# k and v of the first four tiles formed tile by tile in the score banks, a new table of orders and loads, and the pooled half of the output products first

### What is the reference?

```python
D_MODEL, SEQ, HEAD_DIM, N_KV_HEADS, Q_PER_KV, WINDOW, BLOCK = 1024, 16384, 64, 2, 4, 128, 128
POOL_WINDOWS = (2, 4, 8, 16)

def banded_attention(q, k, v, rel_bias, sink):
    ...
    s = jnp.einsum('bnqkgd,bnskd->bnkgqs', qb, kw).astype(jnp.float32) * scale
    ...
    s = jnp.where(valid[None, :, None, None], s + bias[None, None], NEG)
    m = jnp.maximum(jnp.max(s, axis=-1, keepdims=True), sk)
    p = jnp.exp(s - m)
    p = p / (jnp.sum(p, axis=-1, keepdims=True) + jnp.exp(sk - m))
    o = jnp.einsum('bnkgqs,bnskd->bnqkgd', p.astype(v.dtype), vw)
    return o.reshape(B, S, N_Q_HEADS * HEAD_DIM)

def multiscale_pool(u, pool_w, pool_scale):
    ...
    y = jnp.einsum('bsgc,gcd->bsgd', y, pool_w.astype(jnp.float32)).reshape(B, S, D_POOL)
    return (y * pool_scale.astype(jnp.float32)).astype(u.dtype)

def reference(x, pre_norm_g, w_in, rel_bias, attn_sink, pool_w, pool_scale, w_out, post_norm_g):
    ...
    h = rmsnorm(x, pre_norm_g[l])
    proj = jnp.einsum('bsd,de->bse', h, w_in[l])
    q, k, v, g_a, u_p, g_p = jnp.split(proj, splits, axis=-1)
    a = banded_attention(q, k, v, rel_bias, attn_sink[l]) * jax.nn.silu(g_a)
    p = multiscale_pool(u_p, pool_w[l], pool_scale[l]) * jax.nn.silu(g_p)
    mixed = jnp.einsum('bse,ed->bsd', jnp.concatenate([a, p], axis=-1), w_out[l])
    x = x + rmsnorm(mixed, post_norm_g[l])
```

### What does the change do?

The core of the diff follows. The whole table `ORDER` is new; only its first and last lines are shown. The casts, the squares and the rest of each engine's operations are otherwise as they were.

```diff
 ORDER_TEXT = """
-xq.0 xr.0 xs.0 xq.1 xr.1 xs.1 warm.8.0 xt.0 xq.2 xr.2 xs.2 warm.8.1 xt.1 xq.3 xr.3 xs.3 warm.8.2 xt.2 warm.8.3 xt.3
-    cast.0 cast.1 xq.4 xr.4 k.0 xs.4 cast.2 v.0 xt.4 cast.3 qj.0 qj.1 cast.4 cast.5 qj.2 xq.5 xr.5 xs.5 qj.3 xq.6 xr.6 xs.6 q.0.0
-    xt.5 xq.7 xr.7 q.0.1 xs.7 q.0.2 q.0.3 xt.6 k.1 xq.8 xr.8 xs.8 bias xt.7 v.1 xq.9 xr.9 xt.8
-qk.0.0 xs.9 q.1.0
-qk.0.1 cast.6 q.1.1 pt.0.0
...
-qk.15.3 pv.15.0 ot.14 of.12 oh.13.1 pt.15.2 oi.14.0 oh.14.0 pv.15.1 pt.15.3 of.13 oi.14.1 oh.14.1 st.14 on.15 rs.13 pv.15.2
-    pv.15.3 ot.15 of.14 rs.14 sr.15 oh.15.0 of.15 oh.15.1 rs.15 st.15
+cast.0 xq.0 scr tab xr.0 warm.8.0 warm.8.1 xq.1 xs.0 xs.1 xr.1 xr.2 cast.1 xr.3 xr.4 xt.0 xt.1 kt.0 kt.1 xs.2 xs.3 xq.2 xq.3 xq.4 xq.5 xt.2 xt.3 xs.4
+    xt.4 bias kt.2 kt.3 cast.2 cast.3 qj.0 qj.1 v.0 qj.2 cast.4 cast.5 xs.5 qj.3 xr.5 k.0 zero q.0.0 q.0.1 xq.6
+qk.0.0
+qk.0.1 xt.5 pt.0.0 xs.6 pt.0.1 q.0.2 xq.7 q.0.3 xq.8 xr.6 xr.7
+qk.0.2 xr.8 xs.7 xq.9 k.1 v.1 xt.6 xs.8 xr.9
+qk.0.3 xt.7 xt.8 cast.6 cast.7 cast.8 cast.9 pt.0.2 xs.9 pv.0.0
...
+qk.15.3 ot.14 st.13 of.13 pv.15.0 rs.12 rs.13 oi.14.0 st.14 oi.14.1 oh.14.0 pt.15.2 pt.15.3 sr.14 oh.14.1 pv.15.1 pv.15.2 pv.15.3 on.15 oi.15.0 ot.15
+    of.14 of.15 oi.15.1 oh.15.0 rs.14 oh.15.1 st.15 rs.15 sr.15
...
+FRONT_TEXT = """
+early.0 slot.0 early.1 slot.1 slot.2 slot.3 slot.4 slot.5 early.2 early.3 early.4 bias.0 slot.6 early.5 bias.4 bias.1 bias.5 slot.7 slot.8 bias.2
+    bias.6 bias.3 bias.7 slot.9 early.6 early.7 early.8 poolw.0 early.9
+"""
...
     def bank(tok):
+        if tok in (("k", 0), ("v", 0)):
+            return sS[:, 0 if tok[0] == "k" else 1, :]
...
         def store(t):
+            if t == 15:
+                sp.wait_ge(sig["dve_res"], 2)
+                sp.dma_start(out=y_d[t * 128:(t + 1) * 128, 0:512], in_=os_[:, t % 2, 0:512]).then_inc(sig[f"os{t % 2}"], 16)
+                sp.wait_ge(sig["dve_res"], 3)
+                sp.dma_start(out=y_d[t * 128:(t + 1) * 128, 512:1024], in_=os_[:, t % 2, 512:1024]).then_inc(sig[f"oh{t % 2}"], 16)
+                return
...
-        for i in range(4):
-            load(i)
-        for i in range(2):
-            load_w_in(i, early[i], f"lw{i}")
-        load(4)
-        for i in range(2, 6):
-            load_w_in(i, early[i], f"lw{i}")
-        load(5)
+        for kind, i in FRONT:
...
-                if tok == ("xs", 2):
-                    sp.wait_ge(sig["scr"], 16)
-                    for h in (0, 4, 1, 5):
-                        load_bias(h)
-                if tok == ("xs", 3):
-                    for h in (2, 6, 3, 7):
-                        load_bias(h)
-                    for i in range(6, EARLY):
-                        load_w_in(i, early[i], f"lw{i}")
...
-            elif kind == "k":
+            elif kind == "kt":
+                e = tok[1]
+                cols = slice(e * 128, (e + 1) * 128)
+                pe.wait_ge(sig["dve_hT"], e + 1)
+                for dk in range(8):
+                    if dk % 4 == 0:
+                        wait_job(dk // 4)
+                    m = pe.matmul(bank(("k", 0))[:, cols], lhsT=Win_b[:, dk, 512:640], rhs=hT[:, dk, cols], start=(dk == 0), stop=(dk == 7))
+                if e == 3:
+                    m.then_inc(sig["pe_group"], 1)
+                for dk in range(8):
+                    m = pe.matmul(bank(("v", 0))[:, cols], lhsT=hT[:, dk, cols], rhs=Win_b[:, dk, 640:768], start=(dk == 0), stop=(dk == 7))
...
                 second = ("oi", t, half) in PLACE and kind == "oh"
                 tok = ("oh", t, half)
-                if half == 0:
+                if not second and half == 0:
+                    pe.wait_ge(sig["dve_post"], 4 * (s + 1))
+                if kind == "oh" and half == 0:
                     pe.wait_ge(sig["dve_cat"], t + 1)
-                    pe.wait_ge(sig["dve_post"], 4 * (s + 1))
...
-                for ek in range(4 if second else 0, 4 if kind == "oi" else 8):
-                    if t == 0 and half == 0:
-                        pe.wait_ge(sig["pool_wout"], ek + 1)
+                eks = (4, 5, 6, 7) if kind == "oi" else (0, 1, 2, 3) if second else (4, 5, 6, 7, 0, 1, 2, 3)
+                for ek in eks:
+                    if t == 0 and half == 0 and ek == 4:
+                        pe.wait_ge(sig["pool_wout"], 8)
...
+            elif kind == "zero":
+                dve.wait_ge(sig["act_k"], 2)
+                dve.memset(sS[:, 0, 0:1], 0.0).then_inc(sig["dve_zero"], 1)
+                dve.wait_ge(sig["act_v"], 1)
+                dve.memset(sS[:, 1, 384:385], 0.0).then_inc(sig["dve_zero"], 1)
...
             elif kind == "rs" and tok[1] in SHARED_RS:
                 t = tok[1]
+                if t == 15:
+                    landed(dve, tok)
+                    dve.wait_ge(sig[f"os{t % 2}"], 16 * (t // 2))
+                    dve.wait_ge(sig["pool_rstd2"], t + 1)
+                    for half in range(2):
+                        cols = slice(512 * half, 512 * half + 512)
+                        dve.wait_ge(sig["dve_out"], 2 * t + half + 1)
+                        dve.scalar_tensor_tensor(out=os_[:, t % 2, cols], in0=bank(("oh", t, half)), scalar=rstd2[:, t:t + 1], in1=slot(tok)[:, cols],
+                                                 op0=ALU.mult, op1=ALU.add).then_inc(sig["dve_res"], 1)
+                    continue
...
             elif kind == "of":
                 t = tok[1]
...
+                if t == 15:
+                    for half in range(2):
+                        dve.wait_ge(sig["act_sqo"], 2 * t + half + 1)
+                        dve.tensor_tensor(out=bank(("oh", t, half)), in0=bank(("oh", t, half)), in1=gpost[:, 512 * half:512 * half + 512], op=ALU.mult
+                                          ).then_inc(sig["dve_out"], 1)
+                    continue
...
-            elif kind == "rs":
+            elif kind == "rs" and tok[1] < 15:
```

More of the change, by code:

```diff
@@ L76 @@
[L76 to L134, removed]
@@ new lines @@
+qk.0.2 xr.8 xs.7 xq.9 k.1 v.1 xt.6 xs.8 xr.9
+qk.0.3 xt.7 xt.8 cast.6 cast.7 cast.8 cast.9 pt.0.2 xs.9 pv.0.0
+qk.1.0 pv.0.1 q.1.0 edge q.1.1 q.1.2 uh cast.10
+qk.1.1 u.0.0 pv.0.2 wa.0.0.0 pt.0.3
+qk.1.2 u.0.1 wout.0 yt.0.0 u.0.2 q.1.3 cast.11 wa.0.1.0 cast.12 wa.0.1.1 xt.9 cast.13 pt.1.0 wout.1
+qk.1.3 u.0.3 yt.0.1 pt.1.1 cast.14 cast.15 pv.0.3 k.2 cast.16 wa.0.2.0 wa.0.2.1 on.0 ga.0.0 wa.0.2.2
+qk.2.0 ga.0.1 pt.1.2 cast.17 gate.ga.0.0 gate.ga.0.1 yt.0.2 gate.ga.0.2 wout.2 wout.3 ga.0.2 ga.0.3 wa.0.3.0 wa.0.3.1 wa.0.3.2 pv.1.0
@@ new lines @@
+qk.2.1 gate.ga.0.3 ot.0 gp.0.0
+qk.2.2 pv.1.1 pt.1.3 pt.2.0 gp.0.1 gate.gp.0.0 pv.1.2 pt.2.1
+qk.2.3 u.1.0 wa.0.3.3 gate.gp.0.1 pv.1.3 yt.0.3 on.1 v.2 dt.3.0 dt.3.1 pt.2.2
+qk.3.0 pp.0.0 pp.0.1 yt.1.0 u.1.1 wout.4 post.0.0 uc.1 gp.0.2 pv.2.0 pv.2.1
+qk.3.1 pt.2.3 gate.gp.0.2 gate.gp.0.3 wa.1.0.0 wout.5 wout.6 post.0.1 wa.1.1.0 wa.1.1.1 gp.0.3 ga.1.0
+qk.3.2 ga.1.1 pv.2.2 pv.2.3 u.1.2 on.2 ot.1 gate.ga.1.0 yt.1.1 u.1.3 wa.1.2.0 wa.1.2.1 wa.1.2.2 post.0.2 xq.10
+qk.3.3 ot.2 post.0.3 xq.11 xq.12 xr.10 dt.3.2 pp.0.2 pv.3.0 dt.3.3 dt.4.0 yt.1.2 pp.0.3 ga.1.2 ga.1.3 post.1.0 gate.ga.1.1
@@ new lines @@
+qk.4.0 pv.3.1 pv.3.2 dt.4.1 gate.ga.1.2 gate.ga.1.3 gp.1.0 gate.gp.1.0 xs.10 dt.4.2 pv.3.3
+qk.4.1 wout.7 pp.1.0 oh.0.0 oh.0.1 xr.11 xr.12 xs.11 xs.12
+qk.4.2 dt.4.3 xt.10 sr.0 dt.5.0 wa.1.3.0 rs.0 on.3 gp.1.1 of.0
+qk.4.3 wa.1.3.1 oh.1.0 wa.1.3.2 wa.1.3.3 sr.1 dt.5.1 gate.gp.1.1 oh.1.1
+qk.5.0 xq.13 ot.3 pv.4.0 xt.11 gp.1.2
+qk.5.1 yt.1.3 gate.gp.1.2 of.1 pv.4.1 xr.13 xs.13 oh.2.0 oh.2.1 rs.1 post.1.1
+qk.5.2 pp.1.1 xt.12 st.0 st.1 gp.1.3 sr.2
+qk.5.3 gate.gp.1.3 pv.4.2 pv.4.3 q.2.0 q.2.1 on.4
@@ new lines @@
+qk.6.0 uc.2 oh.3.0 of.2 xt.13 dt.5.2 post.1.2 dt.5.3 xq.14 sr.3
+qk.6.1 pp.1.2 dt.6.0 dt.6.1 q.2.2 q.2.3 pv.5.0 post.1.3 st.2 oh.3.1 pv.5.1 pv.5.2
+qk.6.2 of.3 u.2.0
+qk.6.3 v.3 ot.4 rs.2 pp.1.3 rs.3 xr.14
+qk.7.0 on.5 pv.5.3 u.2.1 k.3
+qk.7.1 xq.15 u.2.2 yt.2.0 dt.6.2
+qk.7.2 dt.6.3 dt.7.0 wa.2.0.0 yt.2.1 oh.4.0
+qk.7.3 on.6 dt.7.1 dt.7.2 oh.4.1 dt.7.3 wa.2.1.0 wa.2.1.1 wa.2.2.0 ot.5 pv.6.0 wa.2.2.1 yt.2.2 pv.6.1 pv.6.2 ga.2.0 pv.6.3 wa.2.2.2 of.4 u.2.3 sr.4
+    pv.7.0 xq.16
+qk.8.0 st.3 gate.ga.2.0 oh.5.0 xr.15 dt.8.0 pv.7.1 xs.14 ga.2.1 xt.14
@@ new lines @@
+qk.8.1 dt.8.1 pv.7.2 dt.8.2 oh.5.1 yt.2.3 ot.6 wa.2.3.0 wa.2.3.1 wa.2.3.2 wa.2.3.3 pv.7.3
+qk.8.2 on.7 dt.8.3 dt.9.0 gate.ga.2.1 ga.2.2 xq.17
+qk.8.3 ga.2.3 dt.9.1 gate.ga.2.2 oh.6.0 st.4 gate.ga.2.3 pv.8.0
+qk.9.0 gp.2.0 gp.2.1 of.5 dt.9.2 sr.5 rs.4 xr.16
+qk.9.1 xs.15 xt.15 gp.2.2 dt.9.3 pv.8.1 gate.gp.2.0 gate.gp.2.1 gate.gp.2.2
+qk.9.2 post.2.0 xt.16 pp.2.0 gp.2.3 dt.10.0 xt.17 pv.8.2 pv.8.3 on.8
+qk.9.3 ot.7 q.3.0 oh.6.1
+qk.10.0 q.3.1 dt.10.1 xr.17 st.5 xs.16 xs.17 sr.6 uc.3 gate.gp.2.3
+qk.10.1 rs.5 dt.10.2 of.6 sr.7 rs.6 oh.7.0 pv.9.0
@@ new lines @@
+qk.10.2 post.2.1 dt.10.3 post.2.2 post.2.3 pp.2.1 pp.2.2 k.4 pv.9.1 rs.7 dt.11.0
+qk.10.3 on.9 pv.9.2 pv.9.3 oh.7.1
+qk.11.0 pp.2.3 u.3.0 u.3.1 q.3.2 pv.10.0 of.7
```

(78 more changed lines are left out.)

25 lines of the change are left out of this document (10 added, 15 removed).

### What did one profiled run look like?

One profiled execution on the slowest core, in us unless ns is written; L12 is line 12 of the kernel. 1 busy time (PEld: TensorE's weight loads), 2 busy tenths in 40 slices (PEclk: granted clock), 3 DMA queues, 4 the chain that ended last, 5 costly groups with the idle time before them and its releaser, 6 DMA issues.

```text
span 281.2 us, 7477 instructions; the slowest of 8 cores (275.9 to 281.2 us)
## 1 busy us (share of the span) xinstructions
PE 249.6 (89%) x2002; PEld 144.2 (51%) x2002; DVE 186.3 (66%) x452; ACT 178.2 (63%) x459; POOL 147.5 (52%) x202
## 2 busy tenths in 40 slices
...
GB/s 150 288 331 314 248 247 335 308 216 268 251 159 83 245 202 230 156 60 258 220 58 194 252 127 176 147 132 189 166 58 57 125 251 110 273 131 175 10 216 75
DMA packets 55271, 52.63 MB, mean 187 GB/s; under 512 B 40448, under 2 KB 43168, under 8 KB 55232
## 3 DMA queue, kind: packets, MB, share of 16 engines
...
## 4 chain that ended last, share of the span: by engine, by line
PE 66%; DMA 10%; DVE 6%; issue 6%; SPq 6%; ACT 2%; POOL 2%; DVEq 0%; ACTq 0%; POOLq 0%
PE ring L571 31%; PE ring L656 15%; PE sS L600 6%; DMA sb_slots<-x_ext 5%; DMA y<-sb_os 3%; PE ob L623 3%; SPq L429 3%; PE ring L538 2%; SPq L420 2%; PE ring L547 2%; DMA sb_PT<-sb_P 2%; DVE sb_os L856 2%; PE ring L527 2%; PE ring L610 2%; PE ring L631 1%
## 5 line engine op out<-in xcount | busy, mean ns | idle before, releaser
L571 PE MATMUL ring<-sb_hT,sb_Win_b 128*128 128x512 bf16 (+4 forms) x608 | 113.8, 337 | 0.4 <-DVE sb_hT L773 0.4
L742 ACT ACTIVATE sb_P<-sb_sc,sb_nm 128x385 bf16<-128x385 f32 x128 | 77.9, 609 | 42.2 <-DVE sb_nm L807 32.2
L807 DVE CUSTOM_DVE_ANT_0 sb_sc<-sS,sb_B 128x385 f32<-128x385 f32 x128 | 66.4, 555 | 21.8 <-PE sS L600 18.3
L571 PEld LDWEIGHTS ring<-sb_hT,sb_Win_b 128*128 128x128 bf16 x608 | 54.1, 98 | 46.6 <-issue 2.6
L656 PE MATMUL ring<-sb_Wout_b,sb_G 128*128 128x512 bf16 x256 | 61.6, 386 | 3.1 <-DVE sb_os L856 1.2
L988 POOL TENSOR_TENSOR sb_os<-sb_os,sb_slots 128x1024 f32<-128x1024 f32 (+1 forms) x16 | 35.4, 2221 | 14.6 <-DVE sb_os L856 14.6
L656 PEld LDWEIGHTS ring<-sb_Wout_b,sb_G 128*128 128x128 bf16 x256 | 24.4, 99 | 30.4 <-issue 6.1
L600 PE MATMUL sS<-sb_kz,sb_qT 128*128 128x384 bf16 x128 | 32.0, 327 | 1.1 <-DVE sb_nm L807 1.0
L891 POOL TENSOR_SCALAR sb_r<-sb_ms 128x1 f32<-128x1 f32 x16 | 4.8, 300 | 52.3 <-ACT sb_junk L748 52.1
L856 DVE SCALAR_TENSOR_TENSOR sb_os<-ring,sb_rstd,sb_gpost 128x512 f32<-128x512 f32 x32 | 22.5, 745 | 10.8 <-POOL sb_rstd L893 7.2
L748 ACT ACTIVATE sb_junk<-ring 128x512 bf16<-128x512 f32 x32 | 18.8, 587 | 15.0 <-PE ring L656 14.6
...
## 6 DMA issues: line engine op xcount, KB each, us to landing
...
sb_os<-w_in SPq DMA_DIRECT2D x2, 512.0 KB, 12.3
```

The lines of the kernel that those rows point to most:

```text
L571: m = pe.matmul(bank(tok)[:, off:off + m_], lhsT=Win_b[:, dk, wcol:wcol + 128], rhs=hT[:, dk, col:col + m_], start=(dk == 0), stop=(dk == 7))
L742: act.activation(out=P[:, (n - 1) % 3, 31 + 385 * g:416 + 385 * g], in_=sc[:, g, :], func=AF.Exp, bias=nm[:, g:g + 1], scale=-1.0, accum_o ...
L807: dve.tensor_tensor_reduce(out=sc[:, g, :], in0=sS[:, g, 0:385], in1=B[:, 4 * g + c, ::-1], scale=-1.0, scalar=3e38, op0=ALU.add, op1=ALU. ...
```

### How long did it take before?

| | before |
|---|---|
| median of 3 runs | 282.89 us (282.22 to 283.35) |
| profiled execution | 282.26 us |
| its span on the slowest core (core 6) | 281.2 us |
| spans of the eight cores | 275.9 to 281.2 us |
| TensorE matmuls busy | 249.6 us, 89% |
| VectorE, ScalarE, GpSimd busy | 186.3, 178.2, 147.5 us |
| last matmul of core 6 ends | 274.08 us |

### What happened to the run time?

Change in run time: -1.4%.

The kernel after takes 278.78 us (278.36 to 279.22, 4 runs) against 282.56 us before in the same session: a ratio of 0.9862, 95% interval 0.9834 to 0.9891, that is 3.8 us off. The profiled execution's slowest core has a span of 277.7 us (281.2 us before); the eight cores take 270.8 to 277.7 us (275.9 to 281.2 us before). In two experiments one execution had a slow die and is left out of the medians (315.9 us with the front undone, 291.95 us with the bias wait moved later); the latter is the one that was profiled, and only a core of its other die is shown.

What follows compares the result with a forecast made beforehand. TensorE was taken as the limit from about 44 us to 255 us, with only the ends to shorten: 282.9 - 1.5 (front) - 3.0 (tail) = 278.4 us, plus 0.3 us for new waits: 278.7 us, range 275.8 to 281.8 us.

Steps and rivals of the forecast that it cites:

- the ending: After the last gate product: output matmuls moved into earlier waits and a fused last step, together a gain of 3.0 us.
- the front: TensorE's pause while x arrives: block 0's scores start before x tiles 5 to 9 are through, gaining 1.5 us.
- the middle: Reordered work between front and end: new waits there add 0.3 us.
- The matmuls taken out of the last stretch: Last tile: eight of 16 output matmuls run in the two waits ahead, removing some 2.4 us of 5.23 us.
- The fused last step: Behind the squares: two fused steps and an earlier store gain 1.2 us; tile 14's addition may eat 0.6 us.
- The strongest way to slower: TensorE catches the full DMA queue, drops to half clock, loses more in the middle: 284.5 us; chance of slower 0.09.

Runs made afterwards that it cites:

- the front undone: The kernel after with the order and code of before up to the fourth pair of block 1, new order and ending kept: 277.22 us, ratio 0.9802 to before.
- the bias wait moved later: The kernel after with work on x tiles 6 to 8, k and v of tiles 4 and 5 and two q products ahead of block 0's third pair: 285.56 us.

### Why was the prediction right in its total and wrong in most of its terms?

**The measured outcome and its main cause.** The kernel went from 282.56 to 278.78 us. The main cause is the new ending: put alone into the kernel before, it gave 278.15 us against 282.98 us, a ratio of 0.9844. The rest of the new order gave about 0.9 us more (277.22 us with the old front kept), and the new front took 1.7 us back (by the ratios 0.9862 and 0.9802). By medians: 282.98 - 4.8 (ending) - 0.9 (middle) + 1.5 (front, between two sessions) = 278.8 us. The forecast, 278.7 us, had 3.0 us for the ending, 1.5 us for the front and 0.3 us lost in the middle. It came out on the measured time because the errors cancel, and that is luck.

**The matmuls taken out of the last stretch: right in kind, too small.** The forecast said that eight of the last 16 output matmuls, which need only pooled inputs, would run in the two waits ahead of them (put at 0.9 us each; they are 1.20 and 0.89 us) and that this removes 2.4 us of the 5.23 us that the 16 took. On core 0, from the start of the last gate product to the start of the last square, the kernel before takes 6.24 us (267.82 to 274.06) and the kernel with the ending alone 2.68 us (265.06 to 267.74): 3.6 us less. The step that was mis-sized is the price of the 16: it was taken as work alone, so that the remaining eight would go on at the old rate. The 5.23 us for 16 matmuls were partly at half clock: granted clock 0.74 from 268.5 to 275 us on cores 0 and 6, where core 1 stayed at 1.00 and took 3.61 us. Filling the waits also kept TensorE at 2.4 GHz. Put alone, with dummy matmuls in those waits and no work removed, this clock effect was worth 1.1 to 1.2 us (282.37 us against 283.48 us, ratio 0.9957, 0.9940 to 0.9973). On core 0, one of those that had been at half clock, it is more: from the start of the last transposes to the end of the last matmul 6.58 us before, 4.89 us with the dummy matmuls, 3.01 us with the new ending. So of the 3.6 us there 1.7 us are clock and 1.9 us are moved work, close to the 1.73 us that eight matmuls take at full clock. The Trainium skill, in "TensorE: Matmul & The Clock Gate", part 1 on the clock gate, says that a monitor halves the array's clock when the engine has lately been idle; the trace agrees, with 5.2 to 5.3 us on five cores after two waits of 1.20 and 0.89 us, and full clock on all eight with the waits filled. The three cores that kept full clock over the same waits show that a profile of one core doesn't tell this: the hint was that 5.23 us for 16 contradicts 1.73 us for eight in the same chain.

**The fused last step: right, 0.6 to 0.8 us.** The forecast counted 1.2 us for two fused steps and the earlier store, less 0.6 us for the addition of tile 14 standing before them. From the start of the last square to the end of the span it was 6.9 us before and 6.2 us with the ending alone on core 0, 7.0 and 6.4 us on core 6, and 5.7 us in the kernel after (core 6). The VectorE addition of tile 14 does stand there (0.68 us), and in the kernel with the ending alone it meets GpSimd's last power. These are rows of both engines in that kernel, core 0:

```profile
269.13 0.68 DVE L833 TENSOR_TENSOR sb_os<-sb_os,sb_slots 128x512 f32<-128x512 f32 x1
269.14 1.09 POOL L913 TENSOR_TENSOR sb_rstd<-sb_r,sb_nhalf 128x1 f32<-128x1 f32 x1
```

GpSimd's power on 128x1 took 1.09 to 1.10 us there on all eight cores, where the two started within 0.01 us of each other. In the kernel after the power started 0.09 to 0.10 us ahead of the addition and took 0.56 us, again on all eight cores, and the addition kept its 0.68 us. The Trainium skill, in "SBUF — State Buffer", section "SBUF: two separate sides", says that a VectorE operation with two SBUF inputs and a GpSimd operation that reads SBUF exclude each other for the length of the instruction; the trace of the ending alone agrees, as 1.09 us is about the 0.56 us of the power plus most of the 0.68 us of the addition; that of the kernel after does not, as there the two overlap and neither is longer.

**The front: wrong sign.** The forecast said that scores of block 0, started while x was still arriving, would give TensorE work in its pause from 31 to 43 us and gain 1.5 us. The scores did start 5.2 us earlier (35.4 against 40.6 us, mean of the cores), and from 30 to 40 us TensorE was busier (7.49 against 6.20 us on core 6), yet the first score of block 2 came 3.7 us later, and the new front alone made the kernel 2.8 us slower (285.71 us against 282.98 us, ratio 1.0098). The step that failed is that work in the pause is time won: the change put back what the work after the pause needs. What the runs show in its place:

- The work after the pause is the q products of the second segment, and they need x tile 8. They start at 47.9 us instead of 41.0 us (mean of the cores; 49.39 instead of 40.54 us on core 6). On six of the eight cores of the kernel after, TensorE's last wait before them is one of 0.41 to 0.62 us for x tile 8. ScalarE squares this tile at 40.8 instead of 35.7 us: the square stands in the new list behind the exponentials of block 0's first two pairs and two copies of q. VectorE scales the tile at 44.6 instead of 38.1 us, so that 1.3 us more are lost there, where the third pair and its bias rows stand ahead of it. These are ScalarE's square and VectorE's scaling of tile 8 on core 6, before and then after, and TensorE's wait on core 0 after:

```profile
35.34 1.06 ACT L677 ACTIVATE sb_junk<-sb_slots 128x1024 bf16<-128x1024 f32 x1
37.77 0.86 DVE L766 TENSOR_SCALAR sb_xb<-sb_slots,sb_rstd 128x1024 bf16<-128x1024 f32 x1 [2.40 <-POOL sb_rstd L887]
```

```profile
40.53 1.05 ACT L709 ACTIVATE sb_junk<-sb_slots 128x1024 bf16<-128x1024 f32 x1
45.64 0.74 DVE L794 TENSOR_SCALAR sb_xb<-sb_slots,sb_rstd 128x1024 bf16<-128x1024 f32 x1
```

```profile
47.76 5.34 PE L600 MATMUL ring<-sb_hT,sb_Win_b 128*128 128x512 bf16 x24 [0.41 <-DVE sb_hT L801]
```

- In between TensorE waits for the pairs' round through VectorE and ScalarE, 1.09, 1.08 and 1.95 us on core 6. The q products stand in the list behind all four pairs of block 0, but that alone doesn't hold them: with the x tiles and two q products moved ahead of the third pair, those products started only 0.7 us earlier (47.0 against 47.7 us, mean of cores 0 to 3), behind a wait of 1.20 to 1.42 us for x tile 8, which ScalarE squared no earlier.
- The first q products start at 26.99 us instead of 24.51 us on core 6. The k and v weights, now issued ahead of x tile 0 and between x tiles 0 and 1, push x tile 1 back: the square of it starts at 13.24 us instead of 8.96 us. TensorE waits 1.97 us for it on the slowest core and 3.33 us on core 0, with two of four groups of warming matmuls gone, and then runs the first k and v products at half clock (eight 128-column matmuls in 1.06 us, where later ones take 0.61 us).

That the second set of bias rows, on which VectorE waited 3.3 us with x tiles behind it, is the main cause was a theory of this study and fell: with the x tiles taken out from behind that wait the time stayed at after's (280.02 us, ratio 0.9872 against 0.9862). The x tiles then came earlier against the scores, but TensorE's own order held the q products, behind the fourth pair's round. That the late squares on ScalarE are the main part of the front's loss of 1.7 to 2.8 us, and how it divides among the points above, is read from traces alone: no kernel ran with those squares put earlier.

**The middle: wrong sign, small.** The forecast added 0.3 us for new waits. With the ending the same, the new order behind the front is 0.9 us faster (277.22 against 278.15 us), inside the intervals of both. The mean span of the eight cores is 3.0 us shorter (272.5 against 275.5 us), and why the slowest core gains so much less is open. One loss inside the middle can be read from the kernel after: the slowest core's TensorE is busy for all of the 100 us from 160 to 260, where it had 4.4 us idle before, but it has 3.4 us idle from 120 to 160 us (1.3 us before). Here are core 6's rows, first after and then before:

```profile
120.00:160.00 40.00, 36.62 (x327) 23.33 (x325) 24.71 (x68) 26.63 (x74) 20.47 (x22) 1.00 0.72 182
160.00:260.00 100.00, 100.00 (x820) 57.52 (x819) 74.38 (x202) 69.92 (x198) 53.52 (x62) 1.00 0.74 162
```

```profile
120.00:160.00 40.00, 38.67 (x367) 25.66 (x365) 25.96 (x71) 27.52 (x77) 20.41 (x20) 1.00 0.81 168
160.00:260.00 100.00, 95.56 (x756) 53.33 (x754) 75.80 (x195) 66.23 (x186) 49.00 (x56) 1.00 0.73 154
```

**The strongest way to slower** in the forecast, TensorE catching up with the full DMA queue and losing in the middle, did not happen. Something like it came only when q products were pulled still further forward: that kernel took 1.0114 of before, and TensorE waited 2.38 us for the cast of the u weights, but this cast stood behind exponentials on ScalarE and not behind a transfer.
